# Hybrid decoder layer on eight cores: first products from x without its norm, weight tiles held back behind x

## What was changed

For v0 and g0 of pass 0, U is first made as F * gain, without the inverse root, as the blocks of x arrive; the products are made from that, and VectorE multiplies the inverse root in while it evicts them. ScalarE then makes the sigmoid of g0 in place. U with the norm is made afterwards, for half 0 between the blocks of half 1, and serves z0 and z1 and everything that follows. The first four tiles are done as two pairs, each with both halves, and not as four tiles per half. The loads of the second, third and fourth weight tile wait for the third quarter of half 0 and the third and fourth quarter of half 1 of x; the constants are loaded first.

```diff
--- before.py
+++ after.py
@@ -286,38 +286,48 @@
 
             u_seen = set()
 
-            def u_pace(s, h):
-                if (s, h) in u_seen:
+            def u_pace(kind, s, t, h):
+
+                step = "ux" if s == 0 and kind in ("v", "g") and t == 0 else "u"
+                if (step, s, h) in u_seen:
                     return None
-                u_seen.add((s, h))
-                return lambda k: e.wait_ge(dve_done, T.at("dve", "u", s, h, k))
+                u_seen.add((step, s, h))
+                return lambda k: e.wait_ge(dve_done, T.at("dve", step, s, h, k))
 
             def in_tile(kind, s, t, halves, w):
                 for oc in range(2):
                     for h in halves:
-                        group((kind, s, 2 * t + oc, h), "act", w, 256, oc * 128, 16, lambda k, h=h: U[:, h, k, :],
-                              u_pace(s, h))
-                    if s == 0 and 1 in halves and kind in ("v", "g", "z"):
+                        early = s == 0 and t == 0 and kind in ("v", "g")
+                        group((kind, s, 2 * t + oc, h), "dve" if early else "act", w, 256, oc * 128, 16,
+                              lambda k, h=h: U[:, h, k, :], u_pace(kind, s, t, h))
+                        if early and kind == "v" and oc == h:
+                            e.wait_ge(dve_done, T.at("dve", "a0", h, 15))
+                            ones_sum(("N1", 0, h), (accY, accH)[h], "act")
+                            if h == 0:
+                                e.wait_ge(dve_done, T.at("dve", "mss"))
+                                ones_sum(("NM",), mss, "act", 7, 16)
+                    if s == 0 and 1 in halves and kind in ("v", "g", "z") and not (t == 0 and kind in ("v", "g")):
                         meta_group(kind, 2 * t + oc, w, oc * 128, oc)
-
-
-            e.wait_ge(dve_done, T.at("dve", "a0", 0, 15))
-            ones_sum(("N1", 0, 0), accY, "act")
-            e.wait_ge(dve_done, T.at("dve", "mss"))
-            ones_sum(("NM",), mss, "act", 7, 16)
 
             for s in range(NPASS):
                 rest = list(FRONT)
                 if s == 0:
-                    e.wait_ge(dve_done, T.at("dve", "uTm"))
-                    held = [(kind, t, arrive((kind, 0, t))) for kind, t in rest[:4]]
-                    for kind, t, w in held:
-                        in_tile(kind, 0, t, (0,), w)
-                    e.wait_ge(dve_done, T.at("dve", "a0", 1, 15))
-                    ones_sum(("N1", 0, 1), accH, "act")
-                    for kind, t, w in held:
-                        in_tile(kind, 0, t, (1,), w)
-                        leave((kind, 0, t))
+                    for pair in (rest[:2], rest[2:4]):
+                        held = [(kind, t, arrive((kind, 0, t))) if kind != "g" or t > 0 else (kind, t, None)
+                                for kind, t in pair]
+                        for h in range(2):
+                            for i, (kind, t, w) in enumerate(held):
+                                if w is None:
+                                    w = arrive((kind, 0, t))
+                                    held[i] = (kind, t, w)
+                                in_tile(kind, 0, t, (h,), w)
+                        if pair == rest[:2]:
+                            e.wait_ge(dve_done, T.at("dve", "uTm"))
+                            for kind, t, w in held:
+                                for oc in range(2):
+                                    meta_group(kind, oc, w, oc * 128, oc)
+                        for kind, t, w in held:
+                            leave((kind, 0, t))
                     rest = rest[4:]
                 for kind, t in rest:
                     w = arrive((kind, s, t))
@@ -462,7 +472,14 @@
                     e.activation(out=msq, in_=metaT, func=AF.Square).then_inc(act_done, T.up("act", "msq"))
                     root(("N1", 0, 0), r_o)
                     root(("NM",), mrt, 16)
-
+            root(("N1", 0, 1), r_h)
+
+            def first_gates(h):
+                for j in range(2):
+                    half = slice(h * 512, (h + 1) * 512)
+                    e.wait_ge(dve_done, T.at("dve", "g", 0, j, h))
+                    e.activation(out=sgst[:, j, half], in_=sgst[:, j, half], func=AF.Sigmoid).then_inc(
+                        act_done, T.up("act", "g", 0, j, h))
 
...
@@ -481,8 +498,11 @@
                 elif kind == "z":
                     if j >= 4:
                         e.wait_ge(dve_done, T.at("dve", "zkeep", s, j - 4))
-                    elif s > 0 and j == 0 and h == 0:
-                        e.wait_ge(out_kept[0], 64 * s)
+                    elif j == 0 and h == 0:
+                        if s == 0:
+                            e.wait_ge(dve_done, T.at("dve", "u", 0, 0, 15))
+                        else:
+                            e.wait_ge(out_kept[0], 64 * s)
                     e.activation(out=zx[j % 4][:, 15 + h * 512:527 + h * 512], in_=bk, func=AF.Copy).then_inc(
                         act_done, T.up("act", "z", s, j, h))
                 elif kind == "gb":
...
+                        meta_evict(kind, j)
+
+            def meta_evict(kind, j):
+                e.wait_ge(mm_done, T.at("mm", "m" + kind, j))
...
@@ -527,11 +550,14 @@
             for s in range(NPASS):
                 rest = list(FRONT)
                 if s == 0:
-                    for kind, t in rest[:4]:
-                        in_tile(kind, 0, t, (0,))
-                    root(("N1", 0, 1), r_h)
-                    for kind, t in rest[:4]:
-                        in_tile(kind, 0, t, (1,))
+                    first_gates(0)
+                    first_gates(1)
+                    for kind in ("v", "g"):
+                        for j in range(2):
+                            meta_evict(kind, j)
+                    for h in range(2):
+                        for kind, t in rest[2:4]:
+                            in_tile(kind, 0, t, (h,))
                     rest = rest[4:]
                 for kind, t in rest:
                     in_tile(kind, s, t, (0, 1))
@@ -665,35 +691,57 @@
             e.memset(eps[:, 1:2], LN_EPS)
             e.memset(halo_a, 0.0).then_inc(dve_done, T.up("dve", "consts"))
 
-            def first_squares(h):
-                acc = (accY, accH)[h]
-                for k in range(1, 16):
+            def first_step(h, k):
+
+                e.wait_ge(x0_in[h * 4 + k // 4], 16)
+                e.tensor_scalar(out=U[:, h, k, :], in0=F[:, h, k, :], scalar1=gpm[:, k:k + 1], scalar2=None,
+                                op0=ALU.mult).then_inc(dve_done, T.up("dve", "ux", 0, h, k))
+                if k > 0:
+                    acc = (accY, accH)[h]
                     e.wait_ge(act_done, T.at("act", "q0", h, k))
                     if k > 1:
                         e.wait_ge(dve_done, T.at("dve", "a0", h, k - 1))
                     add(acc, acc, hsq[:, (h * 16 + k) % 8, :], "a0", h, k)
 
-            def scaled(h, r):
-                for k in range(16):
-                    e.scalar_tensor_tensor(out=U[:, h, k, :], in0=F[:, h, k, :], scalar=gpm[:, k:k + 1], in1=r,
-                                           op0=ALU.mult, op1=ALU.mult).then_inc(dve_done, T.up("dve", "u", 0, h, k))
-
-            first_squares(0)
+            def scaled(h, k):
+                if k == 0:
+                    e.wait_ge(mm_done, T.at("mm", "g", 0, 1, h))
+                e.scalar_tensor_tensor(out=U[:, h, k, :], in0=F[:, h, k, :], scalar=gpm[:, k:k + 1], in1=(r_o, r_h)[h],
+                                       op0=ALU.mult, op1=ALU.mult).then_inc(dve_done, T.up("dve", "u", 0, h, k))
+
+            def first_evict(h):
+
+                for kind, dst in (("v", vst), ("g", sgst)):
+                    for j in range(2):
+                        e.wait_ge(mm_done, T.at("mm", kind, 0, j, h))
+                        e.tensor_tensor(out=dst[:, j, h * 512:(h + 1) * 512], in0=bank_of(kind, 0, j, h),
+                                        in1=(r_o, r_h)[h], op=ALU.mult).then_inc(dve_done, T.up("dve", kind, 0, j, h))
+
+            e.wait_ge(cst_in, 16)
+            for k in range(16):
+                first_step(0, k)
             e.wait_ge(act_done, T.at("act", "msq"))
             e.tensor_reduce(out=mss, in_=msq.rearrange("p k t -> p t k"), axis=AX.X, op=ALU.add).then_inc(
                 dve_done, T.up("dve", "mss"))
-            e.wait_ge(cst_in, 16)
             inverse(r_o, "N1", 0, 0)
-            scaled(0, r_o)
             inverse(mrt, "NM")
             e.tensor_tensor(out=msq, in0=metaT, in1=mrt.unsqueeze(1).broadcast_to([128, 16, 16]), op=ALU.mult).then_inc(
                 dve_done, T.up("dve", "mscale"))
             e.wait_ge(dve_done, T.at("dve", "mscale"))
             e.tensor_tensor(out=uTm, in0=msq, in1=gpm.unsqueeze(2).broadcast_to([128, 16, 16]), op=ALU.mult).then_inc(
                 dve_done, T.up("dve", "uTm"))
-            first_squares(1)
+            first_evict(0)
```

(35 more changed lines are left out.)

## The program it belongs to

```python
u = rms_norm(h, g_pre_mix)                       # h: 16 meta tokens, then 2048 tokens of x, 2048 channels
z_pool, v_conv, g_conv, gate_a, gate_b = split(u @ w_in)        # 1024, 1024, 1024, 2048, 2048 columns
y_a = causal_multiscale_pool(z_pool, w_pool_grp, pool_scale) @ w_pool_out
a   = v_conv * sigmoid(g_conv)
y_b = silu(layer_norm(depthwise_causal_conv31(a) + b_dw)) @ w_conv_out
m = sigmoid(gate_a) * y_a + sigmoid(gate_b) * y_b
h = h + rms_norm(m @ w_o, g_post_mix)
u = rms_norm(h, g_pre_mlp)
h = h + rms_norm(square(relu(u @ w_up)) @ w_down, g_post_mlp)
return h[:, 16:]
```

## The kernel as it stood

| | before |
|---|---|
| time, median of 3 runs | 3474.67 us (3446.55 to 3746.02) |
| the profiled execution's own time | 3442.72 us |
| its span | 3440.7 us (cores 3431.1 to 3440.7) |
| granted TensorE clock, mean | 0.952 |
| TensorE busy | 3079.5 us, 90% of the span |
| VectorE busy | 1672.6 us, 49% |
| ScalarE busy | 586.8 us, 17% |
| chain that ended last | PE 74%, issue 11%, DVE 8%, DMA 6%, ACT 2% |
| mean of one 128x512 addition on VectorE from PSUM | 691 ns |

### Profiler output for the unedited kernel

How to read it: one execution, slowest core, us unless ns; L and a number is a source line. 1 busy time by engine, 2 the same in 40 slices (tenths; PEclk the granted TensorE clock), 3 DMA queues, 4 the chain that set the end, 5 groups by cost and what they waited for, 6 DMA issues and landing times.

```text
span 3440.7 us, 37566 instructions; the slowest of 8 cores (3431.1 to 3440.7 us)
## 1 busy us (share of the span) xinstructions
PE 3079.5 (90%) x14037; PEld 1381.8 (40%) x14322; DVE 1672.6 (49%) x2010; ACT 586.8 (17%) x985; POOL 115.6 (3%) x221
## 2 busy tenths in 40 slices
PE   1999987986799999999999997699579999999993
PEld 0444433432344444444444443244234444444441
DVE  4699976436401232212759999653650022121246
ACT  2111121132111111001111111203221110100110
POOL 0000000000000000000000000000000000000000
PEclk9999998997899999999999998799789999999997
DMA  6344432663643474434683343146545444334406
GB/s 156 61 73 77 74 62 49 108 121 107 148 78 74 98 154 75 80 74 88 166 204 72 75 80 67 25 78 112 151 124 97 74 79 81 74 74 77 82 18 183
DMA packets 80287, 322.03 MB, mean 94 GB/s; under 512 B 7024, under 2 KB 7280, under 8 KB 52464
## 3 DMA queue, kind: packets, MB, share of 16 engines
q0 software_dynamic: 31248, 227.03, 37.1%
q1 hardware_dynamic: 48864, 92.60, 8.9%
HBM read 513.06 MB, written 33.55 MB: 159 GB/s over the span
## 4 chain that ended last, share of the span: by engine, by line
PE 74%; issue 11%; DVE 8%; DMA 6%; ACT 2%; DVEq 0%; SPq 0%; ACTq 0%
PE pb L271 73%; DMA xst<-h_keep 2%; DMA xst<-x 2%; DMA f<-x 1%; DVE cc L743 1%; DVE f L656 1%; DVE accH L656 1%; DVE f L871 1%; DVE rh L660 1%; PE pb L285 1%; DVE cc L831 0%; ACT pA L557 0%; ACT rs L588 0%; DVE acq L660 0%; DVE u L888 0%
## 5 line engine op out<-in xcount | busy, mean ns | idle before, releaser
L271 PE MATMUL pb<-u,slot 128*128 128x512 bf16 x8525 | 1914.3, 383 | 72.2 <-DVE u L888 22.2
L271 PEld LDWEIGHTS pb<-u,slot 128*128 128x128 bf16 x8704 | 852.0, 98 | 1128.2 <-issue 124.5
L271 PE MATMUL pb<-hid,slot 128*128 128x512 bf16 x4012 | 881.1, 379 | 4.4
L893 DVE TENSOR_TENSOR hid<-rs 128x512 bf16<-128x512 f32 x256 | 177.1, 692 | 889.3 <-ACT rs L588 889.1
L271 PEld LDWEIGHTS pb<-hid,slot 128*128 128x128 bf16 x4096 | 400.4, 98 | 484.4 <-issue 1.1
L743 DVE SCALAR_TENSOR_TENSOR cc<-aa,cst,cc 128x1024 f32<-128x1024 bf16 x480 | 575.0, 1276 | 0.0
L656 DVE TENSOR_TENSOR f<-pb,f 128x512 f32<-128x512 f32 x192 | 132.8, 691 | 411.8 <-PE pb L271 411.3
L588 ACT ACTIVATE rs<-pb 128x512 f32<-128x512 f32 x256 | 152.4, 595 | 1046.6 <-PE pb L271 1046.6
L271 PE MATMUL pb<-pB,slot 128*128 128x512 bf16 x502 | 122.8, 397 | 50.4 <-ACT pB L566 49.9
L656 DVE TENSOR_TENSOR accY<-pb,accY 128x512 f32<-128x512 f32 x105 | 72.1, 687 | 138.8 <-ACT pb L575 138.1
L656 DVE TENSOR_TENSOR f<-f,xst 128x512 f32<-128x512 f32 x128 | 87.8, 686 | 72.1 <-DMA xst<-h_keep 48.7
(11 more groups left out here) (97 smaller groups left out, 1016.2 us busy)
## 6 DMA issues: line engine op xcount, KB each, us to landing
slot<-w_up POOLq DMA_DIRECT2D x64, 1024.0 KB, 8.2
slot<-w_dn POOLq DMA_DIRECT2D x64, 1024.0 KB, 7.9
slot<-w_in POOLq DMA_DIRECT2D x56, 1024.0 KB, 9.6
xst<-x SPq DMA_DIRECT2D x128, 256.0 KB, 3.9
slot<-w_o POOLq DMA_DIRECT2D x16, 1024.0 KB, 15.2
h_keep<-f SPq DMA_DIRECT2D x4, 4096.0 KB, 13.7
xst<-h_keep SPq DMA_DIRECT2D x64, 256.0 KB, 4.8
out<-f SPq DMA_DIRECT2D x16, 1024.0 KB, 6.7
```

The costliest lines, as they stand in the source:

```text
L271: inst = e.matmul(bk, lhsT=w[:, k * n + c0:k * n + c0 + 128], rhs=rhs(k), start=(k == 0), stop=(k == nk - 1))
L893: e.tensor_tensor(out=hid[:, jj, h * 512:(h + 1) * 512], in0=rs[n % NRS], in1=rs[n % NRS], op=ALU.mult).then_inc(dve_done, T.up("dve", "hi ...
```

## On the chip

The edit saved 1.2% of the run time.

Three executions took 3401.75, 3402.37 and 3404.74 us after the change, against 3440.46, 3446.55 and 3474.67 before; their ratio is 0.9876, 95% interval 0.9845 to 0.9907, so the kernel is faster by about 1.2%.

A forecast was written before the change was run, and what follows sets the result against it. Bound by a start-up of loads, x's norm on VectorE, then products: the steps reach 45, 71, 84 and near 112 us for the fifth tile, 37 us earlier; about 3460 us becomes 3422, range 3394 to 3456.

The forecast's parts named there:

- The step that failed: End of the kernel: VectorE later waited 16.3 us for TensorE's layer-norm sums, so the gain should survive to the end.
- The base: Time of the kernel before the change, about 3460 us, from which the forecast gain leaves 3422.
- The gain itself: Start-up: the fifth weight tile starts near 112 us instead of 148.71, 37 us earlier.
- The loads: Start-up: with x and two tiles first, the first half of x is in by 27 us, all by 40.
- The first half: Start-up: first group ends near 33 us; the norm, about 6.5 us, hides behind three more groups of 3.8 us: 45.
- The second half: Start-up, VectorE: 16 scalings, 16 sums and 8 added scalings with the norm, about 26 us, to 71.
- the two later terms: Start-up: three groups and small meta products, 13 us, to 84; then four z groups of each half, 28 us.
- The way to slower: Start-up: second tile's load starves x, held-back tiles and fifth come late, VectorE's added work finds TensorE idle: about 3480 us.

## Afterwards

### Why the prediction was nearly right, and where it failed

The forecast was 3422 us, 3394 to 3456: a base of about 3460 us less the 37 us or so by which the fifth weight tile, from which on TensorE is nearly full, would start earlier. Three executions took 3402 to 3405 us, inside the range and near its low end, and the kernel is faster by a ratio of 0.9876 (0.9845 to 0.9907), within the 2% to which the prediction gave a chance of 0.84. The three other executions took 3637 to 3944 us, so that the median of all six, 3521.04 us, lies above the range; the sum has no term for what lengthened them, and it lengthened the kernel before as well (median of six 3545.45 us).

The main cause: TensorE's dense work begins 36.7 us earlier (the fifth weight tile starts at 111.99 us instead of 148.71), because x arrives ahead of the weights and the first products no longer wait for its norm; and the convolution on VectorE, which ends at nearly the same moment as TensorE's input products and which the pooling products wait for, begins 40.5 us earlier too (94.89 instead of 135.39) and ends 37.5 us earlier. The pooling products that need both, and with them the rest, move by 37.5 us.

- The step that failed: "VectorE later waited 16.3 us for TensorE's layer-norm sums, so the gain should survive". The wait is real and is not time in hand. Some 13 us of work added to the convolution left it at 16.30 us, made TensorE's wait for the pooling evictions grow from 1.47 to 14.53 us and the kernel some 14 us slower: ScalarE's order puts the squares of the last convolution blocks ahead of the pooling evictions that TensorE needs, and the layer-norm sums come after those. The gain survived because the convolution also moved, which the prediction named only beside it.
- The base was mis-sized: about 3460 us lies midway between 3446.55 and 3474.67, the two lowest of the three times measured by then, though the profiled execution had taken 3442.72. Of the seven times of the kernel before that the comparisons use, in two sessions, six are 3440 to 3449 us, some 15 us below the base, which is most of the 20 us by which the point was too high. The gain itself, 38 us by forecast, was 39.5 and 39.9 in the dies' median spans.
- The loads: right for half 0, estimated in by 27 us, in at 25.44. All of x was expected by 40 us and came at 44.65; that cost nothing, since VectorE turned to half 1 only at 46.98.
- That both parts of the change count is shown. With the new order of loads alone the fifth tile starts 12.6 us earlier; with each tile also awaited by itself, 21.8; with the products without the norm (and the order in pairs) but no held-back tile, 17.1; with the whole change 36.7.
- The first half: the first group was put at 33 us and ended there (the sum over partitions follows at 32.84); the norm was to hide behind three groups until 45, and they ended near 46.3.
- The second half: forecast were 26 us of VectorE work, and at the upper prices that the prediction names (0.67 us for a scaling, 0.79 for a square sum) its 16 scalings, 16 sums and 8 added scalings come to 28.7. Measured, the last unnormed block reached TensorE 19.6 us after VectorE turned to half 1 (46.98 to 66.60), because a scaling without the norm takes 0.48 us and not 0.67: a block took 1.0 us, or 1.66 with an added scaling. TensorE gave part of it back: its granted clock had fallen to 0.50, and the next 17 matmuls took 5.84 us. From the last block to the z groups 13 us were forecast and 16.2 measured (66.60 to 82.75); the z groups then took 29.2 us, not 28. That the fifth tile came at 111.99, as forecast near 112, is partly luck: a second half about 6 us too long made up for a late start and for the two later terms that were too short.
- The way to slower, the second tile's load starving x, did not happen: the third and fourth quarter of half 0 were awaited for 0.61 and 1.58 us.

### What to carry to other kernels

Order the first loads by what the first engine in the chain needs, and await each tile only where it is used: loads in the right order brought a third of the earlier start (12.6 of 36.7 us) while all four tiles were awaited together, and 9 us more when each was awaited by itself. A factor per token that commutes with the product can be multiplied in at the eviction, so that the norm runs beside the product and not ahead of it. An engine's idle time is time in hand only if nothing it produces earlier gates the engine it waits for; delay it on purpose to find out.

### What the runs showed of the hardware

Two queues that both had loads waiting did not share the DMA engines by bytes or by time, but packet for packet. Queues of the kernel before from 8.10 to 32.50 us, while the second quarter of x waited beside the weight tiles (packets, MB, share of 16 engines):

```profile
q0 software_dynamic: 473, 3.48, 87.1%
q1 hardware_dynamic: 476, 0.93, 12.8%
```

The weights (q0) and x (q1) moved as many packets each, but a packet of weights held 7.4 KB and one of x 2.0 KB. So x got a fifth of the bytes and an eighth of the engines' time, and 1 MB of it took 24.4 us. With the change but without the held-back tiles it was the same: 502 packets of weights and 505 of x from 14 to 37 us. With the whole change 3.63 MB of x and 1.24 MB of weights landed in the 19.3 us from 25.4 to 44.7. The Trainium skill's page DMA: Bandwidth & Descriptors, section Queues, rings and completion order, says that each DMA engine takes turns between its queues packet by packet; this trace agrees, with 473 packets beside 476 as the profile counts them.

The granted TensorE clock was 0.51 and 0.50 (the 1.2 GHz level) from 50 to 70 us, where TensorE got one block each 1.0 or 1.7 us; it had been 1.00 from 30 to 50 us, with 48 matmuls back to back in 11.29 us. When the blocks were all there, 17 matmuls took 5.84 us, and the 32 after them 7.07, so the first 17 took about 2 us more than at the later rate: in this stretch, pacing TensorE by VectorE cost once more when the pace was over. The rows of the first paced stretch, 18 to 32 us, read 1.00 at one block each 1.0 us, yet a matmul took 0.58 to 0.59 us there as it did at 0.50, and 0.38 us between the two, at 49.66, where the row also reads 1.00. So whether TensorE was at the higher level in that first stretch stays open.
